# A kernel of one transformer step: half of the input projection's columns made early for one token tile only, and for the other tokens as steps of the shared block

## The edit

The columns of `ga`, `gate_a`, `gate_b` and `qb` (eight chunks of 512) are made in the front for token tile 0 alone: 128 columns of tokens in place of 544. All of their weights are still loaded there. The `hT` of the other 416 tokens is written to DRAM (`ht_d`) and read back in the shared block. There 32 late steps, each one weight chunk of 128 columns (512 KB, a new input `w_late`) times 416 tokens, run through the weight ring: 14 of them among tile 0's query and pick steps, 18 in beats 0 to 17. ScalarE evicts them into a stage of three buffers, VectorE multiplies silu(ga) with sigmoid(gate_a), and SyncE writes pairs of chunks to `mix_d`. The steps of tile 1 start later and are laid closer, so that its expert numbers stand in the same beats 56 and 57 as before. The product of the recurrence's output with the gate_a part moves from the recurrence (where `norm` loses one operand) into attention step 2 of each tile; it uses the buffer `gbt`, so gate_b is loaded into `gbt` only after that product, ahead of the merge in attention step 4. In the projection and the recurrence the buffers are placed anew, and the layout of `mix_d` goes by pairs of heads.

```diff
+            units += [(n, name, 0)]
     SLOTS = 4
+    unit_of = {(name, chunks[n][1] // 512, j): u for u, (n, name, j) in enumerate(units)}
     p_unit, p_chain, p_sg, p_sgused, p_out, p_achain = (sem(f"p_{k}") for k in
...
             for n in range(WR, len(chunks)):
                 sp.wait_ge(p_unit, sum(1 for x in units if x[0] <= n - WR))
                 load_w_in(sp, n)
...
+                if name == "gate_a":
+                    sp.wait_ge(p_sgused, 2)
+                else:
+                    for half in range(2):
+                        u = unit_of[(name, half, 0)]
+                        sp.wait_ge(p_free[u % SLOTS], u // SLOTS + 1)
+                sp.dma_start(dap(mix_d, j * P * H * N, [[2 * P, P], [P * 2 * P, H // 2], [1, 2 * P]]),
+                             src[:, :, :].rearrange("p (a b) w -> p a (b w)", b=2)).then_inc(p_mix, 16)
             sp.wait_ge(p_out, 96)
+            sp.wait_ge(p_mix, 48)
...
+                if kind in ("qb", "ga", "gate_a", "gate_b"):
+                    for c in range(4):
+                        for k in range(KD):
+                            last = nc.tensor.matmul(bank(b0, P, P, P * c), wb[:, n % WR, k, P * c:P * c + P], hT[:, k, 0:P],
+                                                    start=k == 0, stop=k == KD - 1)
+                    last.then_inc(p_unit, 1)
+                    continue
...
-                    nc.scalar.activation(tok2(mg_s[:, h, :]), src(u), ACT.Silu).then_inc(free, 1)
+                    nc.scalar.activation(ga0[:, four, :], ps4, ACT.Silu).then_inc(free, 1)
                 elif kind == "fa":
                     nc.scalar.activation(tok2(sn_s[:, h, :]), src(u), ACT.Sigmoid, scale=-1.0).then_inc(free, 1)
...
-                    nc.vector.tensor_tensor(mg_s[:, h, :], mg_s[:, h, :], sg[:, h % 2, :], ALU.mult).then_inc(p_sgused, 1)
+                    v = unit_of[("ga", half, 0)]
+                    dve.wait_ge(p_free[v % SLOTS], v // SLOTS + 1)
+                    dve.wait_ge(p_sg, half + 1)
+                    four = ga0[:, 4 * half:4 * half + 4, :]
+                    nc.vector.tensor_tensor(four, four, sg[:, half, :, :], ALU.mult).then_inc(p_sgused, 1)
                     continue
                 dve.wait_ge(p_unit, u + 1)
                 m = P if j < TILES else ST
                 if kind == "qb":
-                    nc.vector.tensor_scalar(tok2(qb_s[:, 4 * half + j, :]), src(u), float(P) ** -0.5, None, ALU.mult).then_inc(free, 1)
+                    nc.vector.tensor_scalar(qb0[:, 4 * half:4 * half + 4, :], bank(2 * (u % SLOTS)).rearrange("p (h t) -> p h t", t=P),
...
-            def spill(h):
-                sp.dma_start(dap(mix_d, h * P, [[H * P, P], [P * H * P, TILES], [1, P]]),
-                             mg_s[:, h, 0:SEQ].rearrange("p (t c) -> p t c", c=P)).then_inc(r_mix, 16)
-                sp.dma_start(dap(mix_d, TILES * P * H * P + h * ST, [[H * ST, P], [1, ST]]), mg_s[:, h, SEQ:N]).then_inc(r_mix, 16)
+                    w = rows_of(t)
...
-                c.step(nc.vector.scalar_tensor_tensor(mg_s[:, h, :], rstd[:, :], gn[:, 0:1], mg_s[:, h, :], ALU.mult, ALU.mult), r_mg)
+                c.step(nc.vector.tensor_scalar(mg_s[:, h, :], rstd[:, :], gn[:, 0:1], None, ALU.mult), r_mg)
 
...
+
+        e = d // 2
+        if e < PAIRS // 2:
+            return d
+        return 16 + 8 * (e % 2) + 2 * ((e - PAIRS // 2) // 2) + d % 2
     landed = lambda j: 16 * (j // RING + 1)
     jobs_of = lambda q: range(GROUP * q, GROUP * q + GROUP)
...
+    mixed_in = []
+    for n, st_ in enumerate(q0):
+        mixed_in.append(st_)
+        if n >= 5 and n % 2 == 1:
+            mixed_in.append(lates.pop(0))
+    tail0 = []
+    for st_ in picks(0):
+        tail0.append(st_)
+        if len(lates) > LATE - EARLY:
+            tail0.append(lates.pop(0))
+    put(-1, 1e9, *s0_, *att(0), *y0, *norms(0), ("flip", 0, 0), ("h2r", 0, 0), ("h2r", 1, 0), *mixed_in, *tail0, ("spread", 0, 0), ("spread", 0, 1))
+    put(0, 1, *lates)
     for t, b in ((1, 0), (2, 58), (3, 121)):
         ix, tp, ys, qs = tile_steps(t)
         put(b, 2, *ix)
         b1 = b + 2
-        put(b1, 3 if t == 1 else 2, *tp)
-        b2 = b1 + (6 if t == 1 else 9)
+        put(b1, 2 if t == 1 else 2, *tp)
+        b2 = len(lates) + 3 if t == 1 else b1 + 9
         put(b2, 1 if t == 1 else 0.75, *att(t))
         b3 = b2 + (7 if t == 1 else 9)
-        put(b3, 1, *ys)
-        put(b3 + 8, 1, *norms(t))
-        put(b3 + 13, 1, ("flip", t, 0))
-        put(b3 + 14, 1, *qs)
-        put(b3 + 32, 1, *picks(t))
-        put(b3 + 41, 1, ("spread", t, 0), ("spread", t, 1))
-        put(max(b3 + 15, GT * t - HT + 1), 1, ("h2r", 2 * t, 0))
+        put(b3, 1.5 if t == 1 else 1, *ys)
+        b4 = b3 + (6 if t == 1 else 8)
+        put(b4, 1, *norms(t))
+        b5 = b4 + (4 if t == 1 else 5)
+        put(b5, 1, ("flip", t, 0))
+        put(b5 + 1, 1.5 if t == 1 else 1, *qs)
+        b6 = b5 + (13 if t == 1 else 19)
+        put(b6, 2 if t == 1 else 1, *picks(t))
+        b7 = b6 + (5 if t == 1 else 9)
+        put(b7, 1, ("spread", t, 0), ("spread", t, 1))
+        put(max(b5 + 2, GT * t - HT + 1), 1, ("h2r", 2 * t, 0))
         put(32 * (2 * t) + 2, 1, ("h2r", 2 * t + 1, 0))
     S = 175
     put(S, 1, ("sset", 0, 0))
...
@@ -929,6 +993,25 @@
         put(GT * (t + 1), 1, *[("fin", t, k) for k in range(5)])
     put(NG, 1e9, ("fload", TILES, 0), *[("fin", TILES, k) for k in range(5)])
 
+    pieces_w = [(kind, t, k) for q in range(-1, NG + 1) for kind, t, k in beats[q]
+                if kind in ("y", "late") or kind == "query" and k < 2 * PH]
+    use_at, slot_at, nth_at, before = {}, {}, {}, {}
+    held, uses, nxt = [None] * WRING, [0] * WRING, 0
+    for n, piece in enumerate(pieces_w):
+        if piece[0] == "y" and piece[2] == 0:
+            nxt = 0
+        use_at[piece], slot_at[piece], before[piece] = n, nxt, held[nxt]
+        uses[nxt] += 1
+        nth_at[piece] = uses[nxt]
+        held[nxt] = n
+        nxt = (nxt + 1) % WRING
+
+    def spill_of(e):
+
+        if is_silu(e):
+            return None
+        return e - 1 if is_raw(e) else e
+
     with nc.Block() as block:
         @block.sync
...
                 w = rowsof(t)
-                sp.dma_start(dst, dap(mix_d, j * P * H * N + t * P * H * P, [[H * w, P], [w, H], [1, w]])).then_inc(s, 16)
+                sp.dma_start(dst.rearrange("p (a b) w -> p a (b w)", b=2),
+                             dap(mix_d, j * P * H * N + t * P * H * P, [[2 * w, P], [P * 2 * w, H // 2], [1, 2 * w]])).then_inc(s, 16)
 
             def tile_loads(t):
                 w = widths[t]
                 sp.dma_start(bt[:, :, SEQ - w:SEQ], dap(t5x_d, P - 1 + SEQ - w, [[H * 640 - 1, P], [640, H], [1, w]])).then_inc(z_bt, 16)
                 mixed(qbt[:, :, :], 2, t, z_q)
-                mixed(gbt[:, :, :], 1, t, z_tl)
-                mixed(mgt[:, :, :], 0, t, z_tl)
-
-            def chunk(i):
-                if i >= WRING:
-                    sp.wait_ge(w_use, i - WRING + 1)
-                sp.dma_start(wr[i % WRING][:, :, :], dap(a["w_oq"], (i % WCH) * P * KD * P, [[KD * P, P], [P, KD], [1, P]])).then_inc(w_in[i % WRING], 16)
+                mixed(mgt[:, :, :], 0, t, z_ga)
+                mixed(gbt[:, :, :], 3, t, z_ga)
+
+            def chunk(piece):
+                kind, t, k = piece
+                i = slot_at[piece]
+                if before[piece] is not None:
+                    sp.wait_ge(w_use, before[piece] + 1)
+                if kind == "late":
+                    src = dap(a["w_late"], late_chunk(k) * P * KD * P, [[KD * P, P], [P, KD], [1, P]])
+                else:
+                    src = dap(a["w_oq"], (k if kind == "y" else KD + k) * P * KD * P, [[KD * P, P], [P, KD], [1, P]])
+                sp.dma_start(wr[i][:, :, :], src).then_inc(w_in[i], 16)
+
+            def late_spill(e):
+                if is_silu(e):
+                    sp.wait_ge(b_mul, nth_mul[e])
+                else:
+                    sp.wait_ge(b_ev, 4 * (e + 1))
+                j = 3 if is_silu(e) else 2 - e // 4
+                pair = (e - PAIRS // 2) // 2 if is_silu(e) else e % 4
+                at = j * P * H * N + P * H * P + pair * P * 2 * P
+                sp.dma_start(dap(mix_d, at, [[2 * P, P], [P * H * P, TILES - 1], [1, 2 * P]]),
+                             stage[:, e % 3, 0:6 * P].rearrange("p (t w) -> p t w", w=2 * P)).then_inc(b_sp[e % 3], 16)
+                at = j * P * H * N + TILES * P * H * P + pair * P * 2 * ST
+                sp.dma_start(dap(mix_d, at, [[2 * ST, P], [1, 2 * ST]]), stage[:, e % 3, 6 * P:2 * BW]).then_inc(b_sp[e % 3], 16)
+
+            def late_ready():
+                for i in range(3):
+                    sp.wait_ge(b_sp[i], 32 * max(nth_spill[e] for e in spilled if e % 3 == i))
 
             def vectors(t):
                 r = rowsof(t)
...
-            for t in range(TILES):
-                if t >= 1:
-                    sp.wait_ge(u_top, 16 * t)
```

(136 more changed lines are left out.)

96 lines of the change are left out of this document (53 added, 43 removed).

## What the kernel has to compute

```python
mod = silu(c) @ w_ada + b_ada; h = x * (1 + sc1) + sh1
z = h @ w_in                                  # 1024 x 8004
qa, fa, ia, ga, qb, kb, vb, qi, ki, wi, gate_a, gate_b = split(z)
logf = log(lb + (1 - lb) * sigmoid(fa))
oa, s_new = hgrn2_recurrence(silu(qa), logf, ia, s0)        # 8 heads, 128x128 state
oa = oa * rsqrt(mean(oa ** 2) + eps) * a_gnorm * silu(ga)
ob = sparse_attention(qb, qi, wi, ...)                      # indexer, top-k keys, T5 bias
merged = sigmoid(gate_a) * oa + sigmoid(gate_b) * ob
x  = LN1(ALPHA * x + g1 * (merged @ w_out))
h2 = x * (1 + sc2) + sh2
# product keys: 8 heads, the best 16 of 16384 experts each
eid, g = peer_search(h2 @ w_peer_q, sub_keys)
x  = LN2(ALPHA * x + g2 * sum(g * gelu(u[eid] . h2) * v[eid]))
```

## Where the time went without the edit

| | before |
|---|---|
| median of 3 runs | 2815.28 us (2809.22 to 2821.74) |
| profiled execution | 2813.65 us, span 2811.9 us |
| TensorE: matmuls (PE), weight loads (PEld) | 1966.6 us (70%), 1090.1 us (39%) |
| VectorE (DVE) | 1457.0 us (52%) |
| ScalarE (ACT), GpSimd (POOL) | 516.7 us (18%), 700.3 us (25%) |
| mean granted TensorE clock | 0.816 |
| DMA | 786.41 MB, 280 GB/s over the span |

### One profiled run, no edit

The page is one execution under the profiler, slowest core; times in us unless marked ns, Lnnn a source line. Parts: engine busy times, 40 slices in busy tenths (PEclk is TensorE's granted clock), DMA queues, the critical chain, the costliest instruction groups (busy, mean ns, idle before and its releaser), DMA issues.

```text
span 2811.9 us, 25968 instructions
## 1 busy us (share of the span) xinstructions
PE 1966.6 (70%) x8208; PEld 1090.1 (39%) x8208; DVE 1457.0 (52%) x2961; ACT 516.7 (18%) x1812; POOL 700.3 (25%) x609
## 2 busy tenths in 40 slices
PE   7799999995785526666566675575763466676856
PEld 2288888542564503343124341133431121353511
DVE  2000000116653767579684687783787399525374
ACT  0000000002211114222242222251212111202121
POOL 0000000002210033434333523333523223224242
PEclk9899999997776768798778797688987778667679
DMA  8611211104225479999999999989999799989897
GB/s 276 250 60 60 90 60 60 65 2 113 56 57 187 125 311 400 419 395 416 400 387 390 420 394 415 375 319 416 413 397 363 266 363 375 365 304 412 325 374 309
DMA packets 210109, 786.41 MB, mean 280 GB/s; under 512 B 26963, under 2 KB 84531, under 8 KB 140196
## 3 DMA queue, kind: packets, MB, share of 16 engines
q0 software_dynamic: 78976, 572.70, 50.8%
q1 hardware_dynamic: 119446, 191.21, 19.3%
q10 hardware_dynamic: 11552, 20.85, 2.5%
HBM read 764.31 MB, written 22.73 MB: 280 GB/s over the span
## 4 chain that ended last, share of the span: by engine, by line
DMA 21%; DVE 17%; issue 14%; PE 10%; SPq 5%; POOL 2%; ACT 1%; ACTq 0%; DVEq 0%; POOLq 0%; another core or an unknown queue 0%
DMA uv<-in_peer_uv,eidr 12%; PE PS L1104 5%; DMA wr<-in_w_oq 4%; DVE uv L1455 3%; DVE m L1485 2%; PE PS L1184 2%; DVE sels L1486 1%; DMA uv<-in_peer_uv,eid 1%; DMA vec<-mod_d 1%; PE PS L1164 1%; SPq L996 1%; PE PS L1235 1%; DMA kvr<-in_cache_v 1%; SPq L1002 1%; POOL uv L1061 1%
## 5 line engine op out<-in xcount | busy, mean ns | idle before, releaser
L1104 PE MATMUL PS<-uv,dg 128*32 128x512 f32 x2176 | 750.5, 767 | 506.3 <-ACT dg L1316 449.1
L1455 DVE CUSTOM_DVE_ANT_0 uv<-uv,h2r 128x1024 f32<-128x1024 f32 x544 | 677.0, 1245 | 499.3 <-DMA uv<-in_peer_uv,eidr 428.5
L1061 POOL DMA_INDIRECT uv<-in_peer_uv,eidr x512 | 562.0, 1098 | 1166.8 <-PE PS L1104 964.4
L1104 PEld LDWEIGHTS PS<-uv,dg 128*32 128x32 f32 x2176 | 202.8, 127 | 919.2 <-ACT dg L1316 593.9
L368 PE MATMUL PS<-hT,wb 128*128 128x272 f32 (+1 forms) x1696 | 391.4, 394 | 16.0 <-PEq L134 16.0
L368 PEld LDWEIGHTS PS<-hT,wb 128*128 128x128 f32 (+1 forms) x1696 | 315.5, 186 | 92.7 <-issue 17.8
L1304 ACT ACTIVATE acts<-dots 128x2 f32<-128x2 f32 x272 | 55.2, 203 | 1221.2 <-DVE dots L1455 1149.1
L1184 PEld LDWEIGHTS PS<-h2T,wr 128*128 128x128 f32 x1280 | 166.9, 211 | 67.3 <-issue 63.8
L1184 PE MATMUL PS<-h2T,wr 128*128 128x128 f32 (+1 forms) x1280 | 179.3, 298 | 1.2 <-ACT h2T L1371 1.1
L513 POOL DMA_DIRECT2D lbp<-in_lb_param x2 | 1.8, 915 | 636.5 <-POOLq L134 636.5
L1316 ACT ACTIVATE dg<-fold,wts 128x32 f32<-128x32 f32 x544 | 140.9, 305 | 0.0
(11 more groups left out here) (251 smaller groups left out, 1798.4 us busy)
## 6 DMA issues: line engine op xcount, KB each, us to landing
wr<-in_w_oq SPq DMA_DIRECT2D x120, 512.0 KB
wb<-in_w_in SPq DMA_DIRECT2D x15, 2048.0 KB, 7.7
w_ada_b<-in_w_ada SPq DMA_DIRECT2D x12, 2048.0 KB, 7.9
h2r<-h_d ACTq DMA_DIRECT2D x32, 256.0 KB
uv<-in_peer_uv,eidr POOLq DMA_INDIRECT x512
kvr<-in_cache_kt SPq DMA_DIRECT2D x64, 128.0 KB
kvr<-in_cache_v SPq DMA_DIRECT2D x64, 128.0 KB
vec<-mod_d SPq DMA_DIRECT2D x12, 512.0 KB
```

The costliest lines, as they stand in the source:

```text
L1061: nc.gpsimd.indirect_dma_start(out=uv[j % RING][:, :], out_offset=None, in_=table, in_offset=bass.IndirectOffsetOnAxis(ids, 0)).then_inc(e ...
L1104: mm = nc.tensor.matmul(PS[ST * g:ST * g + ST, at:at + 512], dg[:, j % DR, :], uv[j % RING][:, D + 512 * half:D + 512 * half + 512], start ...
L1455: c.step(nc.vector.tensor_tensor_reduce(out=uv[j % RING][:, 0:D], in0=uv[j % RING][:, 0:D], in1=h2r[:, q // HT % 2, g % 2, :], scale=1.0, ...
```

## On the chip

New time over old: 0.9862, so faster.

| | before | after |
|---|---|---|
| median | 2812.25 us (2805.26 to 2821.74, 4 runs) | 2771.24 us (2759.98 to 2796.96, 4 runs) |
| profiled execution | 2813.65 us, span 2811.9 us | 2759.98 us, span 2758.2 us |
| TensorE matmuls, weight loads busy | 1966.6 us, 1090.1 us | 1949.9 us, 1038.0 us |
| DMA | 786.41 MB | 811.06 MB |

The ratio after to before is 0.9862, 95% interval 0.9823 to 0.9901: 41 us faster by the medians. That is 1.4%, and clear of noise. TensorE's busy time is nearly the same: the products were moved, not saved.

The account below looks back on a forecast made before the run. TensorE alone was taken to bound the front, late steps to make early beats PE-bound, and DMA to be full from 1010 us. 170 - 35 - 41 - 8 - 15 = 71 us gained: 2745 us, range 2695 to 2795.

Parts of the forecast that it names:

- The sum (71 us): Whole kernel: 170 us gained in the front, less 35, 41, 8 and 15 us given back later.
- a difference under 2%: Whole kernel: the outcome "same", chance 0.03, beside 0.90 for faster and 0.07 for slower.
- Front, 170 us forecast: First twelve chunks, TensorE alone setting the pace: eight chunks made for 128 columns of tokens save 21.3 us each, 170 us.
- The price of a short chunk: Front: 7.8 us of products against 7.7 us for weights to land, so perhaps just DMA-paced at 8.2 us.
- Tile 0's queries and picks, 35 us forecast: Fourteen late steps, 79 us of TensorE work into 49 us of idle, only partly beside DVE's work: 35 us charged.
- a window of 87 us: Tile 0's query and pick steps: PE busy 38 of 87 us, so 49 us idle for late steps to fill.
- Beats 0 to 17, 41 us forecast: First shared-block beats: eighteen late steps lengthen beats from about 5.5 to 7.8 us, PE-bound, 2.3 us each, 41 us.
- The sum of values and late step: First shared-block beats: values of 2.13 us and a late step of 5.65 us on PE make 7.8 us.
- The strongest way to the other side: Clock stays 0.74 and 0.78, beats 10 us, spills and loads wait behind gathers, uv ring empties: near 2835 us; slower 0.07.
- DMA bytes, 8 us forecast: DMA full from 1010 us: each tile's extra gate_a load (0.5 MB) and the rest of the spills add about 8 us.
- the wait for gate_b, 15 us forecast: Shared block: gate_b load issued only after the gate_a product, two beats ahead of the merge: about 15 us over three tiles.
- a landing time of 27 us: Shared block: a gather took 27 us to land, set against gate_b's two beats ahead of the merge.

Follow-up runs that it names:

- the variants: The changed kernel with one product a late step, an eighth of the weights, both, late steps behind the picks, or the old sample layout: 2714.98, 2779.2, 2702.59, 2778.54, 2769.02 us.

## Afterwards

### Why the prediction was right, and where its steps were off

The prediction was 2745 us (2695 to 2795) and faster; measured were 2771 us, 41 us faster against the forecast 67. The direction and the mechanism were right: an early stretch where TensorE is the only limit gets shorter by the products taken out, and a good part comes back where they are put in. The sum (71 us) was too good by 30 us against the medians and by 17 us against the two profiled executions, whose stretches can be told apart. In these the front gave 7 to 10 us more than forecast; tile 0's queries and picks cost 14 us more; 23 us were charged for DMA and for the wait for gate_b and were not found; and 18 us in beats 18 to 63, 18 us in the sample beats and 9 us in the recurrence and the attention of tile 0 behind it were not in the sum. So the mechanism was read well, and that the total came this close is in part luck: errors of both signs made up for one another. The size was also taken as surer than it was: a difference under 2% had been given a chance of 0.03, and 1.4% is what came.

**The main cause.** In the front every microsecond of TensorE is one of time: eight chunks fell from 29.5 to 7.15 us each, and the first twelve from 354 to 177 us. The 32 late steps bring the same work back (184.5 us of TensorE's busy time; in all it is 1966.6 us before and 1949.9 us after), into stretches where TensorE was idle for a part. With seven eighths of the late products left out, and all their loads, evictions and spills kept, the kernel took 2715 us in place of 2771: seven eighths of the moved work cost 56 us where they now stand. With seven eighths of the late weights' bytes left out instead, it took 2779 us: their 14.7 MB cost nothing that shows.

177 us saved and 56 us paid would leave 121 us; 41 were measured. So some 80 us go to other things, as without those products the kernel is 100 us faster than before and not 177. Named below are 12 us of a stall, 10 us of steps laid closer, 6 us in the recurrence and at most 18 us of the sample tile's layout. Taking out the weights' bytes as well gave 12 us more, within the noise. The rest, 20 us or more, no run parts: the eighth of the products that was kept, ScalarE's evictions, the stores of the late columns and a wait for tile 1's queries (below) are in it. With one product a late step, beats 0 to 63 still took 444 us against 393 before, and two stores of 18.5 and 19.0 us stand in their chain of waits.

**Front, 170 us forecast: 177 us.** The price of a short chunk was said to be 8.2 us, paced by its weights' DMA. It was 7.15 us, and TensorE was busy in 176.99 of 177.0 us, also in the last six short chunks, which follow each other: DMA never set the pace, though a chunk's weights took 7.6 us to land. TensorE waited for none of them.

**Tile 0's queries and picks, 35 us forecast: 49 us.** The stretch grew from 78.1 to 127.2 us. It was read rightly as TensorE's: with one product in place of eight it fell to 90.5 us. The products added were right too, 79.7 us of busy time against 79. Wrong was the idle time that they would fill: 49 us were read in a window of 87 us that ran on behind the stretch; in the stretch itself TensorE was idle for 40.1 us of 78.1. And 9.5 us of it stayed idle: 79.7 - 40.1 + 9.5 = 49 us. The order of the late steps among the picks makes VectorE wait 25.9 us for an exponential that stands behind their evictions on ScalarE; putting those late steps behind the picks took the wait away and began the gathers 23 us sooner, but beat 18 came only 3.4 us sooner and the kernel took 2779 us, no better. The idle time that stayed is a stall that the sum had at nothing: SyncE's first late weight load stands ahead of the store of `h2` and waits for a ring buffer, the store goes out at 757.61 us though `h2` is there at 749.83 us, and ScalarE copies no query before it has read `h2` back. TensorE is idle for 9.4 us and slower just behind, 11.5 us in all, and about 12 us stay with one product too. That this is its cause is read from the trace; the store wasn't tried ahead of the load.

**Beats 0 to 17, 41 us forecast: 43 us.** The sum of values and late step was right to 0.2 us (7.8 forecast, 7.62 measured), also in that the clock would be near full: the granted clock was 0.96 where it had been 0.81. The strongest way to the other side named a clock that stays at 0.7 to 0.8. With more work on TensorE it rose, and with seven eighths of the late products left out it was 0.81 again.

**DMA bytes, 8 us forecast, and the wait for gate_b, 15 us forecast.** No wait of VectorE for the gate's load is in the trace, and in tiles 2 and 3, which have the extra load and the late gate_b load but no late steps, beats 64 to 184 took 756.9 us against 760.4 (756 to 762 us in all the traces). These terms were 0 within what the traces can tell. The step that failed: a landing time of 27 us, that of a gather of 1 MB, was set against two beats of lead. The late gate_b load of 512 KB was issued 14.1, 20.7 and 21.5 us ahead of the first merge of tiles 1, 2 and 3, and VectorE wasn't idle ahead of any of these, so it had landed by then. Loads of the same size at the start of tiles 1 and 3 did take 24.4 and 43.3 us, so this was not sure beforehand. And a wait of that size was there, but for another load: the one of tile 1's part of qb, which now stands behind the last store of late columns in SyncE's order. It was issued at 1038.97 us and took 21.24 us to land; TensorE waited 13.1 us for it, 19 to 23 us in the variants, where the kernel before had it loaded 81.9 us ahead.

**Missing: tile 1's steps laid closer.** The diff was read for where tile 1's expert numbers come out, the same beats, but not for what the beats ahead of them cost. Attention starts 13 beats later and queries come at 1.5 a beat, picks at two. The kernel before with this alone took 2824.3 us (ratio 1.0033, interval 1.0011 to 1.0055), about 10 us more. Its beats 18 to 63 grew by 18 us, and so they did in the profiled execution of the change. In the traces of its five variants they grew by 24 to 37 us. Beats 18 to 57 took 261.2 us with the closer steps alone, 268.5 us in the change and 274 to 281 us in the variants, the longer the more TensorE waited for tile 1's part of qb. That this wait is the cause is likely and was not tried; the load wasn't moved.

**Missing: the layout by pairs for the sample tile.** With 32 tokens a pair of heads is a run of 256 B, where a partition had been one run of 1 KB. Three loads took SyncE 2.6, 9.1 and 10.3 us to issue, ahead of the cache pages that the sample beats wait for; beats 185 to 191 went from 81.8 to 99.6 us. With the old layout for that tile alone the issues took 0.4, 0.4 and 1.6 us and the beats 82.4 us. The Trainium skill, in "DMA: Bandwidth & Descriptors" under "Specifications", wants at least 512 B a transfer for line rate; what the traces show to suffer from runs of 256 B is the time of the issue. The kernel with the old layout took 2769 us, so what these 17 us are worth at the end stays open.

**Open.** The recurrence took 6 us longer (211.7 and 217.9 us), though it has less to store; the traces show more wait of VectorE for the same products (45.0 and 55.0 us), and no run looked for the reason. What the late steps' evictions and stores, and the late load of tile 1's qb, cost by themselves wasn't tried either.

### What to carry to other kernels

Work moved from a stretch where its engine is the only limit to one where it is partly idle can pay: here 177 us were saved, and seven eighths of the moved products cost 56 us at the new place. Measure that second number by leaving most of the work out there and keeping its loads and stores; that tells the engine's cost from the bytes'. Then compare the difference with the gain: here 41 us of 121 were left, and the other 80 were in none of the two numbers. Such a move also shifts everything that shares the place: look in the diff at what now stands ahead of each store and each load in a queue's order, at steps pressed closer to make room, and at the shortest contiguous run of every changed layout, for the smallest tile too.

### What the runs showed of the hardware

- The issue of a load from DRAM can hold SyncE for long: 9.13 and 10.32 us for 128 KB in 512 runs of 256 B, with a DMA share of 1.02 around them; 0.43 and 1.59 us for the same loads in 128 runs of 1 KB at the same place of the program, with a DMA share of 1.03. Bytes alone don't tell what a load costs the queue that issues it.
- Taking seven eighths of the products out of the late steps lowered the granted clock of beats 0 to 17 from 0.96 to 0.81, and the busy time of TensorE from 134.33 to 68.30 us.
